# A hybrid conv/mLSTM/MoE layer: v projected token-major, a modulation unit moved, seven convolution taps in the chunk chains

## The chip, the cores and the metric

The kernel runs on one core of a Trainium2 chip, written at the level of engine instructions with semaphores. The metric is the device time of one execution in microseconds (us). Five instruction streams run side by side: TensorE (PE, matrix products into PSUM), VectorE (DVE), ScalarE (ACT), GpSimd (POOL) and SyncE (SP), which issues most of the transfers.

## The reference, cut to what matters

One trunk layer of a diffusion backbone for 128 context and 512 latent tokens, 640 together, with D = 1024. What the change touches is the first sub-layer:

```
shift1, scale1, gate1, shift2, scale2, gate2 = silu(cond) @ w_ada + b_ada
h = rms_norm(x) * (1 + scale1) + shift1
z = h @ w_in + b_in          # a, ga | q, k, v, o | gates i/f | g_ma, g_mb
u = a * sigmoid(ga);  u = depthwise_conv(u, w_dw (31 taps), b_dw)
br_a = silu(layer_norm(u)) @ w_conv_out
br_b = (sigmoid(o) * head_norm(bi_mlstm(q, k, v, i, f))) @ w_mlstm_out
x = x + gate1 * ((sigmoid(g_ma) * br_a + sigmoid(g_mb) * br_b) @ w_o)
x = x + gate2 * hier_moe(rms_norm(x) * (1 + scale2) + shift2)
```

The mLSTM has 4 heads of 128 channels and two directions, and reads v as tokens by channels. All products are in float32 by splitting: each operand is a high part (rounded) and a low part (the remainder), and three products high*high, low*high, high*low are summed.

## The kernel before, in words

**Units.** The work of the first sub-layer is a list of units (`units`, L77), each a weight chunk of 1 MB in one of four buffers (`RING`). Unit g uses buffer g % 4 of `w_raw` and `w_h`; `w_l` lies on `w_raw`, so the low part overwrites what was loaded. A unit of z holds 256 output channels, two tiles of 128 channels by 640 tokens. "ada" units are a piece of the modulation each, 16 small matmuls (L1243), and are needed only late, in the second sub-layer. The order is: eight early modulation units, ga0 a0 ada ga1 a1 ada, then v0 v1 k0 k1 q0 q1 gma0 to gma3 with an ada after each, o0 o1, gmb0 to gmb3, and the output projections.

**A unit's way.** SP (`block.sync`, L819) waits until the unit four back is done on TensorE (`chunk_used`), then issues the load. ScalarE rounds it into `w_h` (`raw_hi`, L1538), in its own program two units ahead of the evacuations. GpSimd subtracts, `w_l = w_raw - w_h` (L948), up to the first merge-gate unit; later ones are subtracted by VectorE. TensorE waits for that (`low_ready`) and runs `gemm` (L1021): 48 matmuls a tile, weights stationary, 320 tokens moving, two PSUM banks.

**v and k.** They come out with channels on the partitions. ScalarE adds the bias and stores them (`vt`, `kt`), TensorE turns each head (`turn_tokens`, five transposes at L956), ScalarE copies them to `vtok`, `ktok`. The small i/f gate product (`gate_groups`, L1104) is ahead of v, its sum (`gate_sum`, L1113) after v's first tile.

**VectorE.** In its own order it multiplies a by sigmoid(ga) (`conv_input`, L2080), runs 31 taps for each of four groups of channels (`conv_taps`, L2104; 128x640 each, the partial sum in PSUM banks 6 and 7), with the gate arithmetic (L2125, L2132 to L2154) between the third group and the fourth. The last `TAPS_LATE` = 4 taps of the fourth group don't use PSUM and are run one per step in the chunk chains. TensorE's `gates_turn` (L1129) needs banks 4 to 7 and waits for all taps that use PSUM (`conv_step`), behind two matmuls that keep its clock up (`keep_clock`).

**Chains.** Eight chains (head by direction) of five steps each are woven into the tiles of the gma units (`chain_hook`). At each step TensorE waits for VectorE's weighting (`p_done`) and for its update of the step before (`num_done`). VectorE goes through the steps one by one: weighting for the next step, in the backward chains four quarter-wide subtractions for the next gma unit (`low_part`, L2198), then a late tap if one is due, then the update of this step.

Of the kernel before, what the change touches and what calls it, by code (L numbers as in the profile page):

```python
# [10 lines left out]
P = 128  # L11
D = 1024
KT = D // P
TP, TL = 128, 512
T = TP + TL
NT = T // P
HALF = T // 2
H, HD = 4, 128
# [11 lines left out]
CAP = P  # L30
OVER = 9
HEAD = 10
TAPS_LATE = 4
PSUM_TAPS = (CK, CK, CK, CK - TAPS_LATE)
NB = NE + OVER
NS = NB + NB % 2
# [41 lines left out]
def units():  # L78

    u = [("mod", n) for n in range(NRAW_ADA)]  # L80
    ada = iter(range(8, 8 + NADA))

    def z(kind, n, with_ada=True):
        for i in range(n):
            u.append((kind, i))
            if with_ada and kind not in ("gmb",) or (with_ada and i < 2):
                k = next(ada, None)
                if k is not None:
                    u.append(("ada", k))

    for i in range(2):
        u.append(("ga", i))
        u.append(("a", i))
        u.append(("ada", next(ada)))
    for kind, n in (("v", 2), ("k", 2), ("q", 2), ("gma", 4), ("o", 2)):
        z(kind, n)
    for i in range(4):
        u.append(("gmb", i))
        k = next(ada, None)
        if k is not None:  # L100
            u.append(("ada", k))
    u += [("wc", 0), ("wm", 0), ("wc", 1), ("wm", 1)]
    u += [("wo", i) for i in range(4)]
    return u
# [10 lines left out]
def psum_tiles():  # L115

    out, by_unit = [], []
    for kind, i in UNITS:
        mine = []
        if kind == "mod" and i % 2:  # L120
            mine = [("mod", i // 2)]
        elif kind == "ada":
            mine = [("ada", i)]
        elif kind in ZKINDS:
            mine = [(kind, 2 * i), (kind, 2 * i + 1)]
            if kind == "v" and i == 0:
                mine = [("gate", 0)] + mine
        by_unit.append([(len(out) + n, *m) for n, m in enumerate(mine)])
        out += mine
    return out, by_unit  # L130
# [40 lines left out]
def build(nc, a, out):  # L171
# [98 lines left out]

    sgt = place("sgt", 40 * K, [P, 2, T])
    at = place("at", 45 * K, [P, 2, T])
    vt = place("vt", SG0, [P, 2, T])
    gz = place("gz", SG0 + 5 * K, [P, 6, T])

    sgb = place("sgb", 40 * K, [P, KT, T])
# [154 lines left out]
    pool_sum, POOL_SUM = consts, 18  # L431
    f_weighted, F_WEIGHTED = consts, 21
    f_scaled, F_SCALED = cs_done, 1

    VROWS = [(V_CTX, a["c_ctx"]), (V_C, a["c"][0]), (V_G1, a["norm1_g"][0]),
# [69 lines left out]
    def chunk_used(eng, g):  # L505

        kind, i = UNITS[g]
        if kind == "mod":
            eng.wait_ge(z_done, i // 2 + 1)
        elif TILES_OF[g]:  # L510
            eng.wait_ge(z_done, TILES_OF[g][-1][0] + 1)
        elif kind in ("wc", "wm"):
            eng.wait_ge(ab_done, 8 * (i + 1))
        else:
            eng.wait_ge(wo_done, NT * (i // 2 + 1))
# [397 lines left out]
    def _(pool):  # L913
# [22 lines left out]
        for g in range(NRAW_ADA, LOW_BY_DVE[0]):  # L936
            if g == UNIT_AT["k", 0]:

                pool.wait_ge(z_done, TILE_AT["gate", 0] + 1)
                pool.memset(gz[0:64, 5, :], 1.0).then_inc(consts, 1)  # L940
                pool.wait_ge(consts, 15)
                pool.memset(gz[0:32, 5, 0:T:P], 0.0).then_inc(consts, 1)
                pool.memset(gz[32:64, 5, P - 1:T:P], 0.0).then_inc(consts, 1)
                pool.wait_ge(consts, 17)
            if UNITS[g][0] == "ada" or g in EARLY_LOW:
                continue
            pool.wait_ge(hi_done, halved(g))
            pool.tensor_tensor(w_l[:, g % RING, :], w_raw[:, g % RING, :], w_h[:, g % RING, :].bitcast(F32),  # L948
                               SUB).then_inc(lo_done, 1)
# [4 lines left out]
    def _(pe):  # L954
# [153 lines left out]
        def gate_sum():  # L1108
# [4 lines left out]
                mm = pe.matmul(psum[:, 4 + q, 0:HALF], gsel[:, :], gz[:, 2, q * HALF:(q + 1) * HALF], start=True, stop=True)  # L1113
            mm.then_inc(wg_hi, 1)

        def turn_tokens(kind, h):

            pe.wait_ge(z_free, TILE_AT[kind, h] + 1)
            if (kind, h) == ("v", 0):
                pe.wait_ge(wg_lo, 2)  # L1120
            n = h if kind == "v" else H + h
            if n:
                pe.wait_ge(turn_free, n)
            src = vt[:, h % 2, :] if kind == "v" else kt[:, h, :]
            for t in range(NT):
                mm = turn(flat[:, 4 * 512 + t * P:4 * 512 + (t + 1) * P], src[:, t * P:(t + 1) * P])
            mm.then_inc(turn_done, 1)

        def gates_turn():  # L1129

            pe.wait_ge(gate_rows, 1)
            pe.wait_ge(turn_free, 2 * H)
            keep_clock(open_tile(TILE_AT["gma", 0]), 2)
            pe.wait_ge(conv_step, sum(PSUM_TAPS))
            for t in range(NT):
# [97 lines left out]
        for g, (kind, i) in enumerate(UNITS):  # L1233
# [15 lines left out]
            if kind == "v" and i == 0:  # L1249
                gate_groups()  # L1250
            for j in range(2):
                n = 2 * i + j
                hook = chain_hook(n) if kind == "gma" else None
# [6 lines left out]
                if (kind, n) == ("v", 0):  # L1260
                    gate_sum()
                if kind in ("v", "k") and n:
                    turn_tokens(kind, n - 1)
                if (kind, n) == ("k", 0):
                    turn_tokens("v", H - 1)
                if (kind, n) == ("q", 0):
                    turn_tokens("k", H - 1)
                if (kind, n) == ("o", 1):
# [124 lines left out]
        pe.wait_ge(hots, 1)  # L1393
        for n in range(2 * NT):
            if n == 0:
                pe.wait_ge(consts, 18)
# [135 lines left out]
    def _(act):  # L1532
# [46 lines left out]
            act.dma_start(cn0[:, ci % 2, HD:HD + 1], a["state_n"][0, 0, d, h].rearrange("(p o) -> p o", o=1)).then_inc(state_in[ci % 2], 16)  # L1579

        def turned(kind, h):
            n = h if kind == "v" else H + h
            act.wait_ge(turn_done, n + 1)
            src = flat[:, 4 * 512:4 * 512 + T].rearrange("p (t n) -> p t n", t=NT)
            dst = vtok[:, h, :, 0:HD] if kind == "v" else ktok[:, h, :, :]
            act.activation(dst, src, ACT.Copy).then_inc(turn_free, 1)

        def gates():

# [84 lines left out]
        def evacuate(tile, kind, i):  # L1674
# [31 lines left out]
            def z(dst, func, base, **more):  # L1706
                act.activation(halves(dst), pair(tile), func, bias=bias(base), **more).then_inc(z_free, 1)
# [11 lines left out]
            elif kind == "gate":  # L1719
                act.wait_ge(h_lo, KT)  # L1720
                act.activation(halves(gz[:, 2, :]), pair(tile), ACT.Copy).then_inc(z_free, 1)
                act.activation(vtok[:, :, :, HD], ones[:, 0:H * NT].rearrange("p (h t) -> p h t", h=H), ACT.Copy)
            elif kind == "v":
                if i >= 2:
                    act.wait_ge(turn_done, i - 1)
                z(vt[:, i % 2, :], ACT.Identity, V_BV)
                if i:
                    turned("v", i - 1)
                else:
                    act.wait_ge(wg_hi, 2)  # L1730
                    act.wait_ge(gsum_done, 1)
                    act.activation(halves(gz[0:64, 0, :]), psum[0:64, 4:6, 0:HALF], ACT.Identity, bias=gsum[:, 0:1])
# [1 line left out]
                                   bias=gsum[:, 1:2]).then_inc(wg_lo, 1)  # L1734
            elif kind == "k":
                z(kt[:, i, :], ACT.Identity, V_BK)
                turned("k", i - 1) if i else turned("v", H - 1)
                if i == 0:
                    gates()
            elif kind == "q":  # L1740
# [84 lines left out]
        for g, (kind, i) in enumerate(UNITS):  # L1825
# [7 lines left out]
                raw_hi(g + 2)  # L1833
            for tile, k, n in TILES_OF[g]:
                evacuate(tile, k, n)
            if ahead and kind == "ada":
                raw_hi(g + 2)
            if kind == "wc":
                raw_hi(g + 3)
# [709 lines left out]
```

## Time and profile before

| | us |
|---|---|
| three runs: median | 727.83 |
| lowest, highest | 724.93, 728.87 |
| the profiled execution | 725.11 |
| its span, first to last instruction | 723.3 |
| busy: TensorE, VectorE, ScalarE, GpSimd | 692.8, 526.7, 344.9, 211.9 |
| taps, 112 with PSUM source and target | 99.7, 0.890 each |
| mean granted TensorE clock | 0.986 |

Times in the rows are us from the span's start unless marked ns. A row of a timeline or of the chain has the start and the duration first; neighbouring instructions of one kind are merged (x48). A bracket at the end tells how long the engine was idle before it, and what ended that. Matmul records overlap, since they are pipelined; how far apart they start is read best from the chain, where durations add up.

### The profile page before, as it was taken

Reading aid. Unit: us, or ns where it says so; the run is one execution under the profiler, and the core shown is the slowest. Engines: PE = TensorE matmul, PEld = TensorE weight load, DVE = VectorE, ACT = ScalarE, POOL = GpSimd, SP = SyncE. Lnnn points to the kernel's source line nnn. Section 1 sums busy time; section 2 is a strip of 40 time slices with the busy share of each in tenths; the row PEclk is TensorE's granted clock in tenths of the full one; section 3 lists DMA queues with packets and bytes.
Section 4 is the critical chain, followed back from the end, with each engine's and each line's share of the span. In section 5 each row is a group of like instructions: output and inputs, shape, how many; then the busy total and the mean of one; then the engine's idle time right before and its main releaser. Section 6 shows DMA issues by size and latency. Waiting matters only on the chain.

```text
span 723.3 us, 11119 instructions
## 1 busy us (share of the span) xinstructions
PE 692.8 (96%) x4409; PEld 605.5 (84%) x4409; DVE 526.7 (73%) x782; ACT 344.9 (48%) x451; POOL 211.9 (29%) x89
## 2 busy tenths in 40 slices
PE   5899999999999999999999999999889999999985
PEld 2499989999898899999999998887368888887762
DVE  3547999999765665945456664556889899988977
ACT  4652232533333443456355121125477888778544
POOL 3004222222200000000000000000229999899575
PEclk9999999999999999999999999999699999999999
DMA  9954155555626446622324335276958999989865
GB/s 321 378 184 141 63 175 175 175 176 185 232 66 93 55 122 125 104 77 62 113 67 150 107 101 186 77 261 239 420 182 336 382 411 411 416 333 394 312 231 208
DMA packets 75607, 149.10 MB, mean 206 GB/s; under 512 B 11302, under 2 KB 54626, under 8 KB 68836
## 3 DMA queue, kind: packets, MB, share of 16 engines
q1 hardware_dynamic: 61572, 125.28, 50.8%
q10 hardware_dynamic: 10096, 12.63, 4.8%
q0 software_dynamic: 3888, 10.49, 4.2%
q8 instruction: 35, 0.57, 0.3%
q14 instruction: 16, 0.13, 0.1%
HBM read 138.29 MB, written 20.05 MB: 219 GB/s over the span
## 4 chain that ended last, share of the span: by engine, by line
PE 79%; DMA 8%; issue 4%; DVE 3%; POOL 3%; ACT 2%; ACTq 1%; POOLq 0%; DVEq 0%
PE psum L1021 37%; PE psum L1297 8%; PE psum L1339 8%; PE psum L956 4%; PE psum L520 3%; PE psum L521 3%; PE psum L526 3%; DMA down_raw<-in_w_e_down 2%; PE psum L1243 2%; PE psum L1173 2%; DMA w_raw<-in_w_ada 2%; DMA xg<-h_d,slot_b 1%; PE psum L1040 1%; PE psum L1175 1%; PE psum L1180 1%
## 5 line engine op out<-in xcount | busy, mean ns | idle before, releaser
L1021 PE MATMUL psum<-hh,w_h 128*128 128x320 f32 x608 | 144.6, 319 | 0.2 <-issue 0.2
L1021 PE MATMUL psum<-hh,w_l 128*128 128x320 f32 x608 | 138.6, 309 | 0.0
L1021 PE MATMUL psum<-hl,w_h 128*128 128x320 f32 x608 | 138.4, 309 | 0.0
L1021 PEld LDWEIGHTS psum<-hh,w_h 128*128 128x128 f32 x608 | 99.9, 188 | 5.9 <-issue 3.6
L2104 DVE SCALAR_TENSOR_TENSOR psum<-conv,taps,psum 128x640 f32<-128x640 f32 x112 | 99.7, 890 | 3.9
L1021 PEld LDWEIGHTS psum<-hl,w_h 128*128 128x128 f32 x608 | 101.6, 188 | 0.0
L1021 PEld LDWEIGHTS psum<-hh,w_l 128*128 128x128 f32 x608 | 101.5, 188 | 0.0
L704 POOL TENSOR_TENSOR ob<-obh,toff 128x260 bf16<-128x260 f32 x1 | 2.0, 1994 | 326.3 <-DVE obh L612 326.3
L738 POOL TENSOR_TENSOR down_l<-down_raw,down_h 128x2048 fp32r<-128x2048 f32 x16 | 87.8, 5488 | 18.8 <-ACT down_h L1856 18.5
L2394 DVE TENSOR_TENSOR w_l<-w_raw,w_h 128x2048 fp32r<-128x2048 f32 x26 | 76.8, 2956 | 11.1 <-ACT w_h L1862 11.1
L948 POOL TENSOR_TENSOR w_l<-w_raw,w_h 128x2048 fp32r<-128x2048 f32 x9 | 41.7, 4635 | 140.6 <-ACT w_h L1538 140.6
L1538 ACT ACTIVATE w_h<-w_raw 128x2048 fp32r<-128x2048 f32 x23 | 43.9, 1911 | 36.0 <-DMA w_raw<-in_w_in 20.7
L520 PE MATMUL psum<-w_h,xh 128*128 128x512 f32 x136 | 54.7, 402 | 0.0
L521 PE MATMUL psum<-w_h,xl 128*128 128x512 f32 x136 | 53.2, 391 | 0.0
L1862 ACT ACTIVATE w_h<-w_raw 128x2048 fp32r<-128x2048 f32 x26 | 49.1, 1919 | 5.5 <-DVE yy L2421 3.5
L1856 ACT ACTIVATE down_h<-down_raw 128x2048 fp32r<-128x2048 f32 x17 | 32.6, 1915 | 12.5 <-DMA down_raw<-in_w_e_down 12.5
L715 POOL DMA_INDIRECT xg<-h_d,slot_i x14 | 33.2, 2369 | 11.5 <-PE psum L956 7.2
L2267 DVE TENSOR_TENSOR w_l<-w_raw,w_h 128x2048 fp32r<-128x2048 f32 x13 | 29.7, 2282 | 5.3 <-ACT w_h L1538 5.3
L1339 PE MATMUL psum<-w_h,mh 128*128 128x512 f32 x80 | 31.1, 389 | 0.0
L1339 PE MATMUL psum<-w_l,mh 128*128 128x512 f32 x80 | 31.1, 389 | 0.0
L1339 PE MATMUL psum<-w_h,ml 128*128 128x512 f32 x80 | 31.1, 389 | 0.0
L520 PEld LDWEIGHTS psum<-w_h,xh 128*128 128x128 f32 x136 | 25.6, 188 | 5.0
(382 smaller groups left out, 1377.9 us busy)
## 6 DMA issues: line engine op xcount, KB each, us to landing
w_raw<-in_w_in SPq DMA_DIRECT2D x20, 1024.0 KB, 7.2
down_raw<-in_w_e_down SPq DMA_DIRECT2D x17, 1024.0 KB, 12.7
w_raw<-in_w_ada SPq DMA_DIRECT2D x16, 1024.0 KB, 9.6
w_raw<-in_w_e_gate SPq DMA_DIRECT2D x13, 1024.0 KB, 7.6
w_raw<-in_w_e_up SPq DMA_DIRECT2D x13, 1024.0 KB, 11.6
w_more<-in_w_ada SPq DMA_DIRECT2D x8, 1024.0 KB, 10.3
y_d<-yy ACTq DMA_DIRECT2D x15, 512.0 KB, 8.2
y_d<-in_x_sample SPq DMA_DIRECT2D x12, 512.0 KB, 8.2
```

Source lines behind the costliest of these rows:

```text
L520: pe.matmul(dst, lh, rh, start=(k == 0), stop=False)
L521: pe.matmul(dst, ll, rh, start=False, stop=False)
L715: pool.indirect_dma_start(out=xg[:, s, :], out_offset=None, in_=h2_d, in_offset=bass.IndirectOffsetOnAxis(ap=index, axis=0), bounds_check= ...
L738: pool.tensor_tensor(down_l[n][:, :], down_raw[n][:, :], down_h[:, s, :].bitcast(F32), SUB).then_inc(d_lo, 1)
L948: pool.tensor_tensor(w_l[:, g % RING, :], w_raw[:, g % RING, :], w_h[:, g % RING, :].bitcast(F32), SUB).then_inc(lo_done, 1)
L1021: mm = pe.matmul(psum[:, p + q, 0:HALF], w, r[:, k, q * HALF:(q + 1) * HALF], start=(k == 0 and x == 0), stop=(k == KT - 1 and x == 2))
L1297: mm = pe.matmul(psum[:, p + q, 0:HALF], w, r[:, 4 * br + k, q * HALF:(q + 1) * HALF], start=(k == 0 and x == 0), stop=(k == 3 and x == 2))
L1339: mm = pe.matmul(psum[:, wo_bank(n), :], l, r, start=(k == 0 and x == 0), stop=(k == KT - 1 and x == 2))
L1538: act.activation(w_h[:, g % RING, :], w_raw[:, g % RING, :], ACT.Copy).then_inc(hi_done, 1)
L1862: act.activation(w_h[:, 2 * s + c, :], raw_of(b, s, c), ACT.Copy).then_inc(e_hi, 1)
L2104: ins = dve.scalar_tensor_tensor(out=after, in0=src, scalar=w, in1=before, op0=MUL, op1=ADD)
L2394: dve.tensor_tensor(low_of(b, s)[:, c, :], raw_of(b, s, c), w_h[:, 2 * s + c, :].bitcast(F32), SUB).then_inc(e_lo, 1)
```

## The change

v is projected with the tokens stationary and 512 weight columns moving: five tiles of 128 tokens, one bank each, from the two v weight chunks at once. Its transposes go away, and its evacuation writes `vtok` directly. The bias is added there by five GpSimd operations from a broadcast row `bvb`, ahead of q's first low part, and the gate stage waits for them (`consts`, 18). The modulation units after v0 and v1 are gone from there; as all later ones move up in the list, the last two now stand behind o0 and o1, and the k units keep one each behind them. `TAPS_LATE` becomes 7, so the taps 5 to 7 of the fourth group are run in the second chain (steps 1 to 3 of it). ScalarE rounds the second v chunk in the middle of a1.

```diff
-TAPS_LATE = 4
+TAPS_LATE = 7
...
-    for kind, n in (("v", 2), ("k", 2), ("q", 2), ("gma", 4), ("o", 2)):
+    u += [("v", 0), ("v", 1)]
+    for kind, n in (("k", 2), ("q", 2), ("gma", 4), ("o", 2)):
         z(kind, n)
...
-            if kind == "v" and i == 0:
-                mine = [("gate", 0)] + mine
+            if kind == "v":
+                mine = [(kind, t) for t in range(NT)] if i else [("gate", 0)]
...
-    vt = place("vt", SG0, [P, 2, T])
+    bvb = place("bvb", SG0, [P, DI])
...
+        elif kind == "v":
+            eng.wait_ge(z_done, TILE_AT["v", NT - 1] + 1)
...
+            if g == UNIT_AT["q", 0]:
+
+                pool.wait_ge(gw_in, 32)
+                pool.wait_ge(z_free, TILE_AT["v", NT - 1] + 1)
+                for t in range(NT):
+                    v = vtok[:, :, t, 0:HD]
+                    ins = pool.tensor_tensor(v, v, bvb[:, :].rearrange("p (h n) -> p h n", h=H), ADD)
+                ins.then_inc(consts, 1)
...
+        def v_tokens(g):
+
+            low_ready(g)
+            low_ready(g + 1)
+            first = g % RING
+            for t in range(NT):
+                p = open_tile(TILE_AT["v", t])
+                for k in range(KT):
+                    l_hi, l_lo = hh[:, k, t * P:(t + 1) * P], hl[:, k, t * P:(t + 1) * P]
+                    w_hi, w_lo = (w[:, first:first + 2, k * 256:(k + 1) * 256] for w in (w_h, w_l))
+                    for x, (l, r) in enumerate(((l_hi, w_hi), (l_lo, w_hi), (l_hi, w_lo))):
+                        mm = pe.matmul(psum[:, p, :], l, r, start=(k == 0 and x == 0), stop=(k == KT - 1 and x == 2))
+                mm.then_inc(z_done, 1)
+                if t == 0:
+                    gate_sum()
...
-            pe.wait_ge(turn_free, 2 * H)
+            pe.wait_ge(turn_free, H)
+            pe.wait_ge(consts, 18)
...
-                if kind in ("v", "k") and n:
+                if kind == "k" and n:
                     turn_tokens(kind, n - 1)
-                if (kind, n) == ("k", 0):
-                    turn_tokens("v", H - 1)
...
+                act.dma_start(bvb[:, :], a["b_in"][0:1, C_V:C_V + DI].to_broadcast([P, DI])).then_inc(gw_in, 16)
             elif kind == "v":
-                if i >= 2:
-                    act.wait_ge(turn_done, i - 1)
-                z(vt[:, i % 2, :], ACT.Identity, V_BV)
-                if i:
-                    turned("v", i - 1)
-                else:
+                act.activation(vtok[:, :, i, 0:HD], psum[:, bank_of(tile), :].rearrange("p (h n) -> p h n", h=H),
+                               ACT.Copy).then_inc(z_free, 1)
+                if i == 0:
...
+                if (k, n) == ("a", 2):
+                    raw_hi(UNIT_AT["v", 1])
```

## Rows read from the trace of the kernel before

**Rows 1.** The page, first part: busy us, share of the span, instructions.
```profile
PE 692.8 (96%) x4409; PEld 605.5 (84%) x4409; DVE 526.7 (73%) x782; ACT 344.9 (48%) x451; POOL 211.9 (29%) x89
```

**Rows 2.** Chain of waits in order of time, v: start, us, what.
```profile
97.73 7.24 PE psum L1021 x48
...
104.97 1.08 PE psum L1113 x4
...
113.09 0.55 PE psum L956 x5
...
130.00 1.00 PE psum L1243 x16
```

**Rows 3.** The same chain, start of the gate stage.
```profile
195.41 0.81 PE psum L956 x7
```

**Rows 4.** Timeline of VectorE from 60 to 196 us.
```profile
102.54 4.16 DVE L2080 TENSOR_TENSOR conv<-at,sgt 128x79 f32<-128x79 f32 x2
...
127.28 0.81 DVE L2125 SCALAR_TENSOR_TENSOR gz<-gz 64x640 f32<-64x640 f32 x1
...
156.61 1.85 DVE L2132 SCALAR_TENSOR_TENSOR gz<-gz 64x640 f32<-64x640 f32 x1
...
164.48 0.82 DVE L2142 TENSOR_TENSOR gz<-gz 64x640 f32<-64x640 f32 x1
...
169.30 0.93 DVE L2101 TENSOR_SCALAR psum<-conv,taps,vcol 128x640 f32<-128x640 f32 x1
...
193.39 0.88 DVE L2104 SCALAR_TENSOR_TENSOR conv<-conv,taps,psum 128x640 f32<-128x640 f32 x1
```

**Rows 5.** Timeline of GpSimd, three of its nine subtractions of weights.
```profile
101.85 4.60 POOL L948 TENSOR_TENSOR w_l<-w_raw,w_h 128x2048 fp32r<-128x2048 f32 x1 [14.13 <-ACT w_h L1538]
...
153.15 4.63 POOL L948 TENSOR_TENSOR w_l<-w_raw,w_h 128x2048 fp32r<-128x2048 f32 x1 [11.73 <-ACT w_h L1538]
169.41 4.64 POOL L948 TENSOR_TENSOR w_l<-w_raw,w_h 128x2048 fp32r<-128x2048 f32 x1 [11.62 <-ACT w_h L1538]
```

**Rows 6.** Chain of waits, output projection (512 moving columns, tokens stationary).
```profile
441.65 54.43 PE psum L1339 x240
```

**Rows 7.** Timelines of SP and ScalarE: one weight chunk's load and its rounding.
```profile
162.22 0.37 SPq L819 DMA_DIRECT2D w_raw<-in_w_in  x1
...
167.41 1.92 ACT L1538 ACTIVATE w_h<-w_raw 128x2048 fp32r<-128x2048 f32 x1 [3.22 <-DMA w_raw<-in_w_in]
```

**Rows 8.** Timeline of VectorE in the first two chains.
```profile
205.57 0.88 DVE L2104 SCALAR_TENSOR_TENSOR conv<-conv,taps 128x640 f32<-128x640 f32 x1
206.37 0.35 DVE L2234 SCALAR_TENSOR_TENSOR cn<-cn,decay,psum 128x129 f32<-128x129 f32 x1
...
220.61 0.35 DVE L2234 SCALAR_TENSOR_TENSOR cn<-cn,decay,psum 128x129 f32<-128x129 f32 x1 [0.23 <-PE psum L1180]
221.30 0.29 DVE L2237 TENSOR_TENSOR num<-psum,inter 128x129 f32<-128x129 f32 x1 [0.34 <-ACT inter L1624]
221.51 0.68 DVE L2198 TENSOR_TENSOR w_l<-w_raw,w_h 128x512 fp32r<-128x512 f32 x1
```

**Rows 9.** Chain of waits, modulation unit behind the second chain.
```profile
221.45 1.00 PE psum L1243 x16
```

**Rows 10.** Chain of waits, last modulation unit, behind the last chain.
```profile
295.08 1.00 PE psum L1243 x16
```

**Rows 11.** Stretches: us, busy (x) PE PEld DVE ACT POOL, PEclk, DMA share, GB/s.
```profile
510.00:511.50 1.50, 0.00 (x0) 0.00 (x0) 1.26 (x7) 1.50 (x2) 0.00 (x0) 1.00 1.01 412
...
525.00:525.50 0.50, 0.50 (x2) 0.28 (x1) 0.50 (x1) 0.00 (x0) 0.00 (x0) 0.77 1.07 434
...
691.00:692.00 1.00, 0.03 (x1) 0.06 (x1) 1.00 (x3) 0.27 (x1) 0.69 (x2) 1.00 0.72 131
...
695.00:696.00 1.00, 1.00 (x4) 0.74 (x3) 0.00 (x0) 0.00 (x0) 0.70 (x2) 0.55 0.95 369
...
719.00:720.00 1.00, 0.00 (x0) 0.00 (x0) 0.73 (x2) 0.20 (x1) 0.00 (x0) 0.90 0.73 295
```

More of the change, by code:

```diff
@@ L430, in build @@
     f_st = sem("f_st")
-    pool_sum, POOL_SUM = consts, 18
-    f_weighted, F_WEIGHTED = consts, 21
+    pool_sum, POOL_SUM = consts, 19
+    f_weighted, F_WEIGHTED = consts, 22
     f_scaled, F_SCALED = cs_done, 1
@@ L1114, in gate_sum @@
             mm.then_inc(wg_hi, 1)
+        def v_tokens(g):
[12 more added lines that the diff above has]
+                    gate_sum()
         def turn_tokens(kind, h):
             pe.wait_ge(z_free, TILE_AT[kind, h] + 1)
-            if (kind, h) == ("v", 0):
+            if h:
+                pe.wait_ge(turn_free, h)
+            else:
                 pe.wait_ge(wg_lo, 2)
[L1121 to L1124, printed above, removed]
+            src = kt[:, h, :]
             for t in range(NT):
@@ L1248, in _ @@
             hi, lo = w_h[:, g % RING, :], w_l[:, g % RING, :]
-            if kind == "v" and i == 0:
-                gate_groups()
+            if kind == "v":
+                if i:
+                    v_tokens(g - 1)
+                else:
+                    gate_groups()
+                continue
             for j in range(2):
@@ L1259, in _ @@
                 gemm(TILE_AT[kind, n], w(hi), w(lo), hook)
-                if (kind, n) == ("v", 0):
-                    gate_sum()
-                if kind in ("v", "k") and n:
+                if kind == "k" and n:
                     turn_tokens(kind, n - 1)
-                if (kind, n) == ("k", 0):
-                    turn_tokens("v", H - 1)
                 if (kind, n) == ("q", 0):
@@ L1395, in _ @@
             if n == 0:
-                pe.wait_ge(consts, 18)
+                pe.wait_ge(consts, 19)
             mm = pe.matmul(psum[:, 6, 0:2 * NS], oa[:, n // NT, n % NT, :], ob[:, n // NT, n % NT, :, :],
@@ L1581, in turned @@
         def turned(kind, h):
-            n = h if kind == "v" else H + h
-            act.wait_ge(turn_done, n + 1)
+            act.wait_ge(turn_done, h + 1)
             src = flat[:, 4 * 512:4 * 512 + T].rearrange("p (t n) -> p t n", t=NT)
-            dst = vtok[:, h, :, 0:HD] if kind == "v" else ktok[:, h, :, :]
-            act.activation(dst, src, ACT.Copy).then_inc(turn_free, 1)
+            act.activation(ktok[:, h, :, :], src, ACT.Copy).then_inc(turn_free, 1)
         def gates():
@@ L1736, in evacuate @@
                 z(kt[:, i, :], ACT.Identity, V_BK)
-                turned("k", i - 1) if i else turned("v", H - 1)
+                if i:
+                    turned("k", i - 1)
                 if i == 0:
@@ L1835, in _ @@
                 evacuate(tile, k, n)
-            if ahead and kind == "ada":
+                if (k, n) == ("a", 2):
+                    raw_hi(UNIT_AT["v", 1])
+            if ahead and kind == "ada" and g + 2 != UNIT_AT["v", 1]:
                 raw_hi(g + 2)
```

## The prediction

> **What bounds the kernel now.** I read the page's busy times first. TensorE is busy 692.8 us of 723.3 [rows 1], so a microsecond taken out of its stream counts unless another engine then holds it up. Next I read the chain of waits in order of time, from the v projection to the chunk chains. TensorE runs through v, k and q without a hole and comes to the gate transposes at 195.41 [rows 2, 3]. Those are behind a wait for VectorE's convolution taps, so the third view is VectorE's timeline. From 60 us on it is back to back, and its last tap ahead of the gates ends at 193.39 + 0.88 = 194.27 [rows 4]. The reader is to see that two engines arrive there within 1.2 us of each other. Whatever TensorE saves ahead of the gates counts only as far as VectorE also comes earlier.
>
> The fourth view, GpSimd's timeline beside VectorE's, decides the case. At 102.54 two small products of 128x79 take 4.16 us together. They start inside GpSimd's subtraction at 101.85 and end when that is over (106.45) [rows 4, 5]. At 156.61 an operation of 64x640 takes 1.85 us where the like one at 127.28 took 0.81; it starts inside the subtraction of 153.15, which ends at 157.78 [rows 4, 5]. Both have two SBUF inputs. The taps, with one input in PSUM, keep their pace throughout. So VectorE's two-SBUF operations stand still while GpSimd subtracts. The Trainium skill (SBUF — State Buffer, Who interferes with whom) says the same: such an instruction contends with a GpSimd instruction that reads SBUF, and the loser waits out the whole instruction. The gate arithmetic between 156.61 and 169.30 consists of such operations, and the following subtraction starts at 169.41, just after it [rows 4, 5].
>
> **v on TensorE.** From 97.73 to 131.0 the trace holds four tiles of 48 matmuls, the gate sum of 1.08, three transposes of 0.55 and two modulation units of 1.00; a fourth transpose comes in k [rows 2]. The new form is 5 x 24 = 120 matmuls of 512 columns. The output projection has this form: 240 in 54.43, so 0.227 us each [rows 6], and 27.2 us. With the gate sum it is 28.3 against 33.3, so 5.0 less, and 5.5 with the fourth transpose. Of this only 1.0 is the wider matmul and 2.2 the transposes; 2.0 is modulation that is merely done later. TensorE would be ready for the gates at 195.4 - 5.5 = 189.9.
>
> The Trainium skill (TensorE: Matmul & The Clock Gate, Back-to-back issue gap) gives N/2.4 + 2.5 ns for one matmul after another, by which 192 of 320 columns and 120 of 512 would differ by only 0.2 us, an estimate that speaks against this part. The trace shows about 11 ns more than that for both forms, so the wide one does win its 1.0. With the sum below it makes no difference, since TensorE waits for VectorE anyway.
>
> **What the earlier TensorE triggers.** A weight buffer is free when its unit is done. The load goes out then, ScalarE rounds it, GpSimd subtracts. For the unit done at 162.2 that was a load at 162.22, rounding at 167.41, subtraction at 169.41, so 7.2 us after the end of the unit [rows 5, 7]. All this now comes 5.5 us earlier: the k unit ends at 156.7 and the subtraction stands at 163.9 to 168.5, inside the gate arithmetic. The one of 153.15 comes to 147.7 and gives back the 1.04 it cost. Then VectorE reaches the operation of 164.48 at 163.44, finishes it at about 164.2 and stands until GpSimd is done, 4.6 us. Net 3.6 later: gate arithmetic over at 172.9 instead of 169.30.
>
> **Three taps out of this stretch.** From 169.30 to 194.27 are 27 taps, 0.924 apart [rows 4]; three fewer are 2.8. VectorE ends at 194.27 + 3.6 - 2.8 = 195.1. TensorE, there since 189.9, stands for 5.2 us and goes on at about 195.2, where it went on before at 195.4. Term one: 0 (from -4.7, if nothing collides and VectorE ends at 190.5, to +0.5).
>
> **The taps in the second chain.** Taps 5 to 7 fall into steps 1 to 3 of the backward chain, beside the subtractions for the next weight unit, ahead of VectorE's update for which the next step on TensorE waits. A tap there costs 0.80 (205.57 to 206.37) [rows 8]. VectorE idles there for 0.23 and 0.34, its last subtraction ends at 221.51 + 0.68 = 222.19 [rows 8], and TensorE wants it at 221.45 + 1.00 = 222.45 [rows 9]. So 2.4 less 0.6 of idle time and 0.3 of slack: 1.6 us, which TensorE stands. Bounds: 0, if TensorE's stream covers them as it did in the first chain, and 2.4. I take 1.6, from the rows of that very place.
>
> **Modulation units.** Both taken out ahead of v come back among the o units. A unit is 1.00 [rows 10], TensorE has no hole there, so 2.0 (bounds 2.0 and 2.4). The weights of the second o unit then have their buffer free only when the last merge-gate unit ends. By 7.2 + 4.6 at most they are ready 11.8 after it, and are wanted after two tiles, transposes and a modulation, some 16 us after. Covered; without that cover a late load would be paid one for one.
>
> **Clock.** A stand of 5.2 us is new. From 510.0 to 511.5 TensorE did nothing and the granted clock was still 1.00; after that it was at 0.50 until about 525.2, in 525.0 to 525.5 it is 0.77 [rows 11]. In the other place work resumed at the very end of 691 to 692 (0.03 us busy), and by 695 to 696 the clock (0.55) was just coming back, after 4 us of work [rows 11]. At the end of the kernel TensorE has been idle for several us when it falls within 719 to 720 (0.90) [rows 11]. So after 5.2 us it should be at the lower level (1.2 of 2.4 GHz) when the gates begin. Dense work restores it in about 4 us, and the gate transposes are thin, so I take 4.8 us at half rate: 2.4 lost. Bounds: 0 if it never falls, 6.7 if it stays low for 13.4, as from about 511.8 to 525.2.
>
> **Edits with one cover each.** The five bias additions on GpSimd are 512 columns of its 2048-column pass, so 5 x 1.16 = 5.8 us (estimate from 4.64 [rows 5]), at about 138 to 144, when GpSimd has nothing else and VectorE is on PSUM taps: 0. Uncovered they would push q's subtraction. Both v halves must be split before v starts. The second one's buffer is free one unit, one modulation and the gate product ahead, 17 us against 11.8: 0. SP is held at the k load until all of v is done (126.0 instead of 113.1); k's second unit is wanted at 141.9 and ready at 137.8: 0, 4 us to spare. ScalarE loses four evacuations of v; it is not on the path. The bias broadcast and its DMA issue: 0.
>
> **Sum.** 0 + 1.6 + 2.0 + 2.4 = +6.0 us on the profiled execution's 725.1, so 731.1. That execution is the lower end of the three runs; their median is 727.8, and I put the change on the median: 733.8.
>
> **Rivals.** (B) As above, but the clock holds, as it still did through the first 1.5 us of the stand at 510 [rows 11]: +3.6, 731.4. Against it speaks the length, 5.2 us. It is on the line between slower and no change. (C) The subtraction doesn't meet the gate arithmetic, because the load lands over 4 us later or GpSimd gets no turn between VectorE's operations: VectorE ends at 190.5, TensorE hardly stands, -4.7 + 1.6 + 2.0 = -1.1, 726.7. Against it: the window is 12 us wide, and at 102 and 156 the collision is in the trace. (D) Faster: VectorE is free as in C, the taps vanish in the second chain as they did in the first (the first chain's taps left no hole on TensorE), and most of the 2.0 is lost in gaps. That gives -4.7 to -3.7, about 723.5. It decides for this side as soon as the last of 24 taps ends before 190.6. (E) The clock stays low for 13 us, as after 511.5: 3.6 + 6.7 = +10.3, 738.1. That TensorE isn't faster with the wide form at all would move only its arrival (by 1 us), not the sum.
>
> **Chances.** Forecast 0.50, B 0.16 (half of it on either side of the line), C 0.16, D 0.10, E 0.08. A measurement tells a change of about 0.5%, 3.6 us, from none. Slower 0.50 + 0.08 + 0.08 = 0.66, same 0.08 + 0.16 = 0.24, faster 0.10. The range from 725.0 to 738.5 leaves out D and the worst of E.
>
> **What would show it.** In the new profile: v's matmuls 0.227 apart and TensorE at the end of v near 126; a gate operation of VectorE of over 4 us near 164, beside a GpSimd subtraction; the last tap ahead of the gates near 195; TensorE idle for about 5 us from 190, PEclk at 0.5 when it resumes; about 1.5 us of stand in the second chain. The prediction is wrong if the gate operations keep their 0.82 (C), if the granted clock stays at 1.00 (B), or if a new wait shows up in the v or o units.

## The result and the profile after

The changed kernel takes 733.11 us (median of 22 runs, 725.49 to 737.19) where the kernel before took 727.31 (22 runs beside it). By the medians it is slower by 5.8 us. Two of its 22 runs, of 736.67 and 737.19, count as slow, and the ratio is formed from the other 20 (their median is 732.8): 1.0064, with a 95% interval of 1.0046 to 1.0082, which is 4.7 us (3.3 to 6.0). So it is slower, clear of noise, by some 5 to 6 us. Three of the 20 runs (725.49, 725.80, 726.72) lie below the median of before; more on them under e2. The profiled execution took 734.65 us, its span is 732.8, and its mean granted clock 0.976 (before: 0.986).

The first part of the page, then its clock row, answer to [rows 1]:

```profile
PE 694.4 (95%) x4317; PEld 601.5 (82%) x4317; DVE 527.3 (72%) x782; ACT 342.2 (47%) x448; POOL 216.9 (30%) x94
...
PEclk9999999999789999999999999999799999999998
```

TensorE is as busy as before. The dip of the clock in slices 11 and 12 (of 18.3 us each) is new. It lies where the gates are. The timeline of TensorE shows where v begins and where k begins behind it, which answers to [rows 2]:

```profile
98.52 0.50 PE L1138 MATMUL psum<-w_h,hh 128*128 128x512 f32 x1
...
126.98 0.45 PE L1032 MATMUL psum<-hh,w_h 128*128 128x320 f32 x2
```

So v takes 28.5 us; the forecast was 28.3. The wait list of TensorE from 130 to 225 us (engine, line, what it waited for: us in total, times, longest), then the chain of waits at the gates, behind the second and the last chain, and in the o units, which answer to [rows 3, 9, 10]:

```profile
PE psum L967 <- DVE conv L2130: 4.9, 1, 4.9
```

```profile
195.73 1.73 PE psum L967 x7
...
227.73 1.00 PE psum L1270 x16
...
301.41 1.00 PE psum L1270 x16
...
318.01 1.00 PE psum L1270 x16
...
335.46 1.00 PE psum L1270 x16
```

TensorE arrives 4.9 us early and then stands until VectorE's last tap. The same seven gate instructions that took 0.81 us before [rows 3] now take 1.73. VectorE's timeline shows why the tap isn't earlier; the rows answer to [rows 4]:

```profile
157.44 0.81 DVE L2158 SCALAR_TENSOR_TENSOR gz<-gz 64x640 f32<-64x640 f32 x1
...
165.16 0.81 DVE L2171 TENSOR_TENSOR gz<-gz 64x640 f32<-64x640 f32 x1
166.01 4.87 DVE L2172 CAST rsplit<-gz 64x640 fp32r<-64x640 f32 x1
...
173.47 0.93 DVE L2127 TENSOR_SCALAR psum<-conv,taps,vcol 128x640 f32<-128x640 f32 x1
...
194.79 0.88 DVE L2130 SCALAR_TENSOR_TENSOR conv<-conv,taps,psum 128x640 f32<-128x640 f32 x1
```

And GpSimd's timeline beside it, which answers to [rows 5]:

```profile
139.06 5.80 POOL L954 TENSOR_TENSOR vtok<-vtok,bvb 128x512 f32<-128x512 f32 x5
148.65 4.63 POOL L959 TENSOR_TENSOR w_l<-w_raw,w_h 128x2048 fp32r<-128x2048 f32 x1 [3.78 <-ACT w_h L1565]
165.91 4.63 POOL L959 TENSOR_TENSOR w_l<-w_raw,w_h 128x2048 fp32r<-128x2048 f32 x1 [12.64 <-ACT w_h L1565]
```

The subtraction takes its turn at 165.91, inside the last gate operation ahead of the cast, and the cast stands until it is over. VectorE's timeline of before has the same cast at its full pace:

```profile
166.22 0.49 DVE L2146 CAST rsplit<-gz 64x640 fp32r<-64x640 f32 x1
```

The operation that took 1.85 us at 156.61 before [rows 4] now takes 0.81, since the earlier subtraction has moved away from it.

The granted clock, in stretches around the stand (columns as in [rows 11]):

```profile
191.00:192.00 1.00, 0.00 (x0) 0.00 (x0) 0.95 (x2) 0.00 (x0) 0.00 (x0) 1.00 0.90 284
192.00:193.00 1.00, 0.00 (x0) 0.00 (x0) 0.95 (x2) 0.00 (x0) 0.00 (x0) 1.00 1.08 386
193.00:194.00 1.00, 0.00 (x0) 0.00 (x0) 0.96 (x2) 0.00 (x0) 0.00 (x0) 0.50 1.95 752
...
196.00:206.00 10.00, 10.00 (x44) 8.42 (x44) 0.71 (x7) 0.63 (x2) 0.00 (x0) 0.50 0.42 144
206.00:207.00 1.00, 1.00 (x8) 1.00 (x7) 0.00 (x0) 0.00 (x0) 0.00 (x0) 0.67 0.00 0
207.00:208.00 1.00, 1.00 (x10) 1.00 (x10) 0.00 (x0) 0.19 (x1) 0.00 (x0) 1.00 0.00 0
```

The clock falls after some 2 us of the stand and stays at the lower level (1.2 of 2.4 GHz) until about 206.7, 11 us after work resumed. In the trace of before it is at 1.00 throughout the same stage:

```profile
195.00:203.00 8.00, 7.95 (x62) 6.77 (x61) 0.71 (x7) 1.34 (x4) 0.00 (x0) 1.00 0.91 281
```

From the start of the gates to VectorE's first chain product (called the gate stage from here on) there are now 12.92 us (195.73 to 208.65), before 8.00 (195.41 to 203.41). The first chain product in VectorE's timeline, before and after:

```profile
203.41 0.29 DVE L2185 TENSOR_TENSOR pt<-st,wt 128x128 f32<-128x128 f32 x1 [4.71 <-ACT st L1659]
```

```profile
208.65 0.29 DVE L2211 TENSOR_TENSOR pt<-st,wt 128x128 f32<-128x128 f32 x1 [7.17 <-ACT st L1684]
```

**Where the 9.5 us of the two spans went.** The start of the kernel is 0.85 us later in this execution (the modulation unit ahead of v begins at 95.22, before at 94.37); that isn't the change. Gates without it: 195.73 - 0.85 - 195.41 = -0.5. Gate stage: +4.9. From the first chain product to the modulation unit behind the second chain 19.08 against 18.04: +1.0. From there to the one behind the last chain: +0.05. From there to the first gmb unit 35.05 against 32.85: +2.2. The rest: +1.0, of which 0.8 lies behind the output projection (228.0 us against 227.2), in a part that the change doesn't touch; in the traces of the experiments below that part took 225.7 to 232.8 us. The sum is 9.5. The medians differ by 5.8 only: this execution lies 1.5 above its median, and the one of before 2.2 below.

### The profile page after: what moved, and what is told of

It is laid out like the page before. It is cut to its first block, busy times and chain, and to the rows that moved or that the text cites. A ratio compares the mean times of both kernels' runs of the same rounds, so it can differ in the third digit from the quotient of the medians.

```text
span 732.8 us, 10931 instructions
## 1 busy us (share of the span) xinstructions
PE 694.4 (95%) x4317; PEld 601.5 (82%) x4317; DVE 527.3 (72%) x782; ACT 342.2 (47%) x448; POOL 216.9 (30%) x94
## 4 chain that ended last, share of the span: by engine, by line
PE 58%; DVE 21%; DMA 8%; issue 5%; POOL 4%; SPq 2%; ACT 2%; POOLq 0%; DVEq 0%
PE psum L1032 20%; DVE psum L2130 13%; PE psum L1324 8%; PE psum L1366 7%; DMA down_raw<-in_w_e_down 4%; PE psum L523 3%; PE psum L524 3%; PE psum L529 3%; PE psum L967 3%; DMA w_more<-in_w_ada 2%; DMA xg<-h_d,slot_b 2%; PE psum L1200 1%; PE psum L1051 1%; SPq L822 1%; POOL down_l L741 1%
## 5 line engine op out<-in xcount | busy, mean ns | idle before, releaser
L1032 PE MATMUL psum<-hh,w_h 128*128 128x320 f32 x544 | 130.1, 320 | 0.2 <-issue 0.2
L1032 PE MATMUL psum<-hl,w_h 128*128 128x320 f32 x544 | 124.4, 310 | 0.0
L1032 PE MATMUL psum<-hh,w_l 128*128 128x320 f32 x544 | 124.4, 310 | 0.0
L2130 DVE SCALAR_TENSOR_TENSOR psum<-conv,taps,psum 128x640 f32<-128x640 f32 x109 | 97.0, 890 | 3.8
L1032 PEld LDWEIGHTS psum<-hh,w_h 128*128 128x128 f32 x544 | 89.7, 189 | 5.0 <-issue 3.1
L1032 PEld LDWEIGHTS psum<-hl,w_h 128*128 128x128 f32 x544 | 91.5, 189 | 0.0
L1032 PEld LDWEIGHTS psum<-hh,w_l 128*128 128x128 f32 x544 | 91.4, 189 | 0.0
L2420 DVE TENSOR_TENSOR w_l<-w_raw,w_h 128x2048 fp32r<-128x2048 f32 x26 | 75.0, 2888 | 11.4 <-ACT w_h L1888 11.4
L2293 DVE TENSOR_TENSOR w_l<-w_raw,w_h 128x2048 fp32r<-128x2048 f32 x13 | 29.7, 2283 | 7.5 <-ACT w_h L1565 7.5
```

Of the source, the lines that this page charges most:

```text
L1032: mm = pe.matmul(psum[:, p + q, 0:HALF], w, r[:, k, q * HALF:(q + 1) * HALF], start=(k == 0 and x == 0), stop=(k == KT - 1 and x == 2))
L2130: ins = dve.scalar_tensor_tensor(out=after, in0=src, scalar=w, in1=before, op0=MUL, op1=ADD)
L2420: dve.tensor_tensor(low_of(b, s)[:, c, :], raw_of(b, s, c), w_h[:, 2 * s + c, :].bitcast(F32), SUB).then_inc(e_lo, 1)
```

## The experiments

Theory A is the one of the forecast: TensorE's gain ahead of the gates is real but ends in a wait for VectorE, which GpSimd's subtraction makes 4.4 us late; the stand costs clock besides; the second chain and the o units cost 1 and 2 us. Against it stand: the gates are late for another reason (R1); the clock is a symptom and costs nothing (R2); the loss lies in the order of the modulation units (R3). All times are medians. The ratios are to the kernel before, run beside each, and are not quotients of the medians: for one pair of kernels the two can differ by 1 to 2 us, so where a difference matters both are given. To compare gates between traces, the start of each is aligned at the modulation unit ahead of v.

**e1: the subtraction waits until the gate arithmetic is over.**

```diff
+            if g == UNIT_AT["q", 1]:
+                pool.wait_ge(gate_max, 1)
```

> The changed kernel, but GpSimd waits with the weight subtraction of the second q unit until VectorE's gate arithmetic is done (gate_max). Theory A (VectorE's cast at 166.0 took 4.87 us because GpSimd held what both share): the cast is back at 0.49, the last tap ahead of the gates comes 4.4 us earlier than 195.7, at about 191.3, TensorE (ready at 190.8) hardly stands, the granted clock stays at 1.00, and the 4.9 us that the gate stage lost to the clock come back too: 724 to 726 us, against 733.1 for the change and 727.3 for before. Rival B (the delay of the cast has another cause, or the time was lost elsewhere): no change, 733. A delayed subtraction is ready at about 173.8 where TensorE wants it at 174.9; if that fails, up to 1 us of stand ahead of the second q unit.

725.86 us, ratio 0.9986 (0.9965 to 1.0007): 7.2 us less than the changed kernel by the medians, 5.7 by the ratios. VectorE's timeline, then GpSimd's:

```profile
165.21 0.49 DVE L2174 CAST rsplit<-gz 64x640 fp32r<-64x640 f32 x1
...
189.61 0.88 DVE L2132 SCALAR_TENSOR_TENSOR conv<-conv,taps,psum 128x640 f32<-128x640 f32 x1
```

```profile
168.44 4.65 POOL L961 TENSOR_TENSOR w_l<-w_raw,w_h 128x2048 fp32r<-128x2048 f32 x1 [15.91 <-DVE gz L2182]
```

The cast is back at 0.49, the last tap ends at 190.5, the gates begin at 190.54 (aligned 5.3 earlier than before), TensorE's wait is 0.2, the clock stays at 1.00, and the gate stage takes 8.2. One wait on an engine off the path removes both terms: R1 is out.

**e2: the changed kernel with its stand filled, 22 clock-keeping matmuls instead of 2.**

```diff
-            keep_clock(open_tile(TILE_AT["gma", 0]), 2)
+            keep_clock(open_tile(TILE_AT["gma", 0]), 22)
```

> The changed kernel, with 22 in place of 2 clock-keeping matmuls in TensorE's stand ahead of the gates (20 more at 0.213 are 4.3 us, inside the stand of 4.9). VectorE is untouched, so the gates start where they did, at 195.7. Theory A (the low clock after the stand cost 4.9 us in the profiled execution): PEclk stays at 1.00, from the gate stage's start to the first chain's first product 8.0 us instead of 12.9, and 728 to 730 us. Rival B (the stage is bound by latencies, the clock costs little): under 1 us gained, 732 to 733.

730.33 us, ratio 1.0039 (1.0023 to 1.0055): 2.8 us less than the changed kernel by the medians, 1.8 by the ratios, whose intervals overlap. The stretches of its trace:

```profile
194.00:196.00 2.00, 2.00 (x11) 0.88 (x9) 1.93 (x3) 0.00 (x0) 0.00 (x0) 1.00 1.11 437
196.00:198.00 2.00, 1.27 (x13) 0.79 (x12) 0.95 (x2) 0.00 (x0) 0.00 (x0) 1.00 0.88 266
198.00:200.00 2.00, 2.00 (x23) 1.86 (x21) 0.17 (x2) 0.00 (x0) 0.00 (x0) 1.00 1.31 464
```

The gates begin when VectorE lets them, at the same aligned time as in the changed kernel (195.0 against 194.9), and the stage takes 8.2 us instead of 12.9. So the clock is a cost of its own (R2 is out): 4.7 us in the traces, 1.8 to 2.8 over the runs. The runs are what counts, and e8 and e11 below show the same with intervals that lie apart.

Of the 22 runs of the changed kernel, four with a mean clock of 0.983 to 0.987 took 725.5 to 730.8 us, and those at 0.974 to 0.981 took 732 or more. The clock alone doesn't explain them: three of the four (725.5 to 726.7) lie below every run of e2 (728.3 to 732.3), whose mean clock was 0.981 to 0.987, and are as low as e1's. It would fit if the subtraction missed the gate arithmetic in them, as in rival C; there is no trace of these runs, so this is not shown.

In the trace of e2 it isn't the cast that stands (it is at 0.49) but a small operation of 128x64 with two inputs ahead of it; in the changed kernel that one took 0.21 us. GpSimd's timeline, then VectorE's:

```profile
165.92 4.94 POOL L959 TENSOR_TENSOR w_l<-w_raw,w_h 128x2048 fp32r<-128x2048 f32 x1 [11.75 <-ACT w_h L1565]
```

```profile
165.55 0.82 DVE L2168 TENSOR_TENSOR gz<-gz 64x640 f32<-64x640 f32 x1
166.30 4.63 DVE L2170 TENSOR_TENSOR stacked<-ident 128x64 fp32r<-128x64 f32 x1
...
170.86 0.81 DVE L2171 TENSOR_TENSOR gz<-gz 64x640 f32<-64x640 f32 x1
```

VectorE loses 4.4 us there (4.63 less 0.21), as much as at the cast in the changed kernel.

**e3: the two modulation units put back ahead of k, behind both v units.**

```diff
-    u += [("v", 0), ("v", 1)]
+    u += [("v", 0), ("v", 1), ("ada", next(ada)), ("ada", next(ada))]
```

> The changed kernel with the two modulation units put back ahead of k, both behind v, so that none stands among the o units. Theory A (ahead of the gates they are free, since TensorE stands there, among the o units they cost 2.2 us): gates start at the same time, the stand is 2.9 instead of 4.9 us, the o stage is 2.2 us shorter: 731 us if the clock still falls, 726 if the shorter stand keeps it up (it fell 2.2 us into the stand). Rival B (modulation costs the same in both places): no change, 733.

A miss: 736.76 us, ratio 1.0137 (1.0112 to 1.0163). The wait list:

```profile
PE psum L1032 <- POOL w_l L959: 10.0, 1, 10.0
```

With two units more in between, k0's chunk falls into the buffer of v0 (g % 4), which token-major v keeps until its last matmul: the load goes out at 127.06, the low part is ready at 138.8. The order of the units is bound to the ring of four. R3 isn't tested by this run; e13 comes nearest to it.

**e4: the kernel before with seven late taps, nothing else.**

```diff
-TAPS_LATE = 4
+TAPS_LATE = 7
```

> The kernel before with one part of the change alone, 7 late taps instead of 4. TensorE is bound by its own stream ahead of the gates there (VectorE was done 1.1 us before it), so three taps fewer gain nothing, and in the second chain they cost 1.0 us (as measured in the changed kernel's trace) to 1.6 (as forecast): ratio to before 1.001 to 1.002, 728.3 to 728.9. Rival B (the taps ahead of the gates are on the path in the kernel before): up to 2.8 us faster, 724.5 to 725.5.

727.92 us, ratio 0.9997 (0.9976 to 1.0019). VectorE is done with the taps 3 us early, the gates don't move (TensorE isn't there yet), and the modulation unit behind the second chain comes 1.0 later relative to the start. That is the price of the three taps in the chain by itself; the runs don't resolve it (expected were 728.3 to 728.9).

**e5: e1, and the late taps in forward chains alone**; four fall into the first chain then, three into the third.

```diff
-            TAPS_IN.append(min(TAPS_IN[-1] + (1 if n % NT else 0), TAPS_LATE))
+            TAPS_IN.append(min(TAPS_IN[-1] + (1 if n % NT and n // NT % 2 == 0 else 0), TAPS_LATE))
```

> The changed kernel with GpSimd's wait for the gate arithmetic as in e1_hold, and the late taps allowed in the forward chains only: four in the first chain, three in the third, where VectorE idles 0.6 to 0.8 us in each step. Theory A (the taps in the backward chain cost 1.0 us because VectorE is full there): the second chain ends 1.0 us earlier than in e1_hold, the third is no longer than before (its modulation unit 24.3 us after that of the second), 724.9 us against 725.9 of e1_hold, ratio to before about 0.997. Rival B (a late tap costs the same wherever it stands, because it is ahead of an update that TensorE waits for): as e1_hold, 725.9.

726.65 us, ratio 0.9992 (0.9969 to 1.0014). From the first chain product to the unit behind the second chain the trace shows 18.0 us as before, not 19.0: in the forward chains, which have no subtractions, the taps cost nothing. From there to the unit behind the last chain it is 73.7 us as in the changed kernel. In the runs it isn't seen: 724.9 was expected.

**e7: the changed kernel with the two modulation units behind q1 instead of o0 and o1**, to fill the stand with useful work.

```diff
         z(kind, n)
+        if kind == "q":
+            u += [("ada", next(ada)), ("ada", next(ada))]
```

> The changed kernel with both modulation units that stood among the o units put behind the last q unit, right ahead of the gates' stand, where no weight buffer is held up (behind v the buffers were: e3_mod_back stood 10.0 us for k's weights). Theory A (they are free there since TensorE stands, and cost 2.2 us among the o units): the gates start at the same 195.7, the stand is 2.9 us instead of 4.9, the o stage 2.2 us shorter: 731 us, or 728 if the clock doesn't fall in the shorter stand (it fell 2.2 us into it). Rival B: no change, 733.

A miss again, 744.78 us, ratio 1.0230 (1.0208 to 1.0252). TensorE's timeline behind the q units:

```profile
190.57 2.89 PE L1272 MATMUL psum<-w_raw,cs 128*32 128x256 f32 x48
...
208.28 1.04 PE L980 MATMUL psum<-onesb,identb 128*128 128x512 bf16 x2 [14.81 <-POOL w_l L961]
```

The first merge-gate chunk now falls into q1's own buffer: its load can't go out before 190.68, and the low part is ready at 208.2.

**e8: e1 with four late taps**, so that VectorE is late by work and not by a collision.

```diff
-TAPS_LATE = 7
+TAPS_LATE = 4
```

> e1_hold with 4 late taps instead of 7. Theory A (VectorE is what the gates wait for): last tap ahead of the gates 2.8 us later (193.3), TensorE stands about 2.5 us there, the second chain costs nothing: +2.8 - 1.0 = +1.8 to e1_hold's 725.9, so 727.7; up to 2 us more if the clock falls in the stand. Rival B (TensorE's own stream sets the gates' start): -1.0, 724.9.

730.57 us, ratio 1.0047 (1.0029 to 1.0066). TensorE waits 3.1 us and the gates begin at 192.50 (aligned 2.4 earlier than before). But the clock falls all the same, later:

```profile
192.00:194.00 2.00, 1.50 (x16) 1.34 (x17) 0.44 (x1) 0.00 (x0) 0.00 (x0) 1.00 1.00 389
194.00:196.00 2.00, 2.00 (x13) 1.86 (x13) 0.14 (x2) 0.00 (x0) 0.00 (x0) 0.63 0.71 198
196.00:198.00 2.00, 2.00 (x7) 1.44 (x6) 0.57 (x7) 0.00 (x0) 0.00 (x0) 0.50 1.36 497
...
200.00:202.00 2.00, 2.00 (x12) 2.00 (x12) 0.00 (x0) 0.62 (x2) 0.00 (x0) 0.67 0.00 0
```

The gate stage takes 11.0 us instead of 8.0. A stand of 3.1 us costs 3 us of clock behind it, and with gates that come 2.4 us earlier than before the kernel is still slower than before. Expected were 727.7 us, up to 729.7 with the clock; the 3 us are more than I allowed for it.

**e9: e8 with the two modulation units behind q1**, meant as the v form by itself: the same edit as in e7.

> The v part alone, as near as the buffers let it be: v token-major with GpSimd's bias, GpSimd's wait as in e1_hold, but 4 late taps as before and the two modulation units behind the last q unit, so still ahead of the gates. Theory A: TensorE would be ready 3.5 us earlier than before, VectorE only 1.0 (the collision of 156.6 is gone), so the gates start about 2 us earlier than before (VectorE done at 193.3) and nothing is given back later: 725.3 to 725.8, ratio 0.997 to 0.998. Rival B (the saving on TensorE counts in full): 723.8. Rival C (token-major v gains nothing): 727.3.

741.04 us, ratio 1.0193 (1.0165 to 1.0222). The same stand, 14.9 us behind the low part of the first merge-gate chunk, so v by itself wasn't measured in run time. What v gives is read from the traces instead: TensorE reaches the gates at 190.8 in the changed kernel and at 189.4 in e8, aligned 190.0 and 189.9, against 195.4.

**e10: one modulation unit behind q1.** The first merge-gate chunk then falls into the buffer of a modulation unit.

```diff
         z(kind, n)
+        if kind == "q":
+            u.append(("ada", next(ada)))
```

> The changed kernel with ONE modulation unit moved from behind o0 to behind q1, ahead of the gates, where its chunk falls in the buffer of an earlier modulation unit. If the stand ahead of the gates is VectorE's (my theory), the unit fills 1.0 us of it: the gates stay at 195.7, the stand is 3.9 us instead of 4.9, and the o stage is 1.1 us shorter: 731.5 to 732.5 us, or less where the shorter stand also spares part of the low clock. If TensorE's own stream set the gates, they would move to 196.7 and the time would stay at 733.1.

736.41 us, ratio 1.0119 (1.0090 to 1.0148), a miss for another reason. TensorE's wait list, then ScalarE's timeline:

```profile
PE psum L980 <- POOL w_l L961: 5.9, 1, 5.9
```

```profile
191.85 0.38 ACT L1739 ACTIVATE modrow<-psum 128x256 f32<-128x256 f32 x1 [0.24 <-PE psum L1272]
192.13 1.90 ACT L1567 ACTIVATE w_h<-w_raw 128x2048 fp32r<-128x2048 f32 x1
```

The load went out at 176.62, but ScalarE rounds a chunk two units ahead in its own program, and that place is now behind the evacuation of a unit that itself stands behind q1. A moved unit moves the rounding of the next but one with it.

**e13: e10 with that rounding ahead of q1's evacuations.**

```diff
+            if (kind, i) == ("q", 1):
+                raw_hi(UNIT_AT["gma", 0])
...
-            if ahead and kind == "ada" and g + 2 != UNIT_AT["v", 1]:
+            if ahead and kind == "ada" and g + 2 not in (UNIT_AT["v", 1], UNIT_AT["gma", 0]):
```

> One modulation unit moved behind q1 as before, and the first merge-gate chunk, which ScalarE rounded only behind that unit's evacuation (at 192.1, so TensorE stood 5.9 us on it), is rounded ahead of q1's evacuations. The chunk lands near 182, its low part is ready near 190, so the new stand goes. If the stand ahead of the gates is VectorE's: gates at VectorE's last tap, about 195.7 less a start offset, stand 3.8 us, o stage 1.1 us shorter than in the changed kernel, 731 to 732.5 us. If something else in the moved unit costs (its load queue, its bank), gates later than VectorE's last tap and 733 us or more.

The trace does as expected. The stand is VectorE's again and shorter by the unit:

```profile
PE psum L969 <- DVE conv L2134: 3.5, 1, 3.5
```

The gates begin at 195.66, the unit cost nothing there, the gate stage takes 11.1 instead of 12.9 us, and the o stage is 1.1 shorter. At the end of the output projection this trace is 3.4 us ahead of the changed kernel's (501.69 against 504.81, started 0.25 later). The runs don't confirm it: 733.25 us, ratio 1.0074 (1.0045 to 1.0102), with six runs from 727.9 to 736.3. Behind the projection this execution needed 232.8 us where that of the changed kernel needed 228.0, in a part that no edit touches. The other traces needed 225.7 to 230.0 us there. So the position of one unit is worth 3 us in the trace, and its worth in run time stays open.

**e11: e8 with 14 clock-keeping matmuls.**

```diff
-            keep_clock(open_tile(TILE_AT["gma", 0]), 2)
+            keep_clock(open_tile(TILE_AT["gma", 0]), 14)
```

> The held subtraction and four late taps, with 14 clock-keeping matmuls ahead of the gates instead of 2. They end about 3 us after TensorE's arrival, so within VectorE's delay. If the 3.0 us that the stage from the gates to the first chain product took longer with two of them is the clock alone: gates at the same 192.5, granted clock 1.00, the stage 8.0 us, 727.0 to 728.2 us. If it is something else (the order of taps and gates), it stays at 11 us and 730.6.

728.57 us, ratio 1.0001 (0.9981 to 1.0021), against 1.0047 (1.0029 to 1.0066) for e8: 2.0 us less by the medians, 3.3 by the ratios, and the intervals lie apart. The gates begin where they did in e8 (aligned 0.35 later), so the difference lies behind them. The stage takes 9.7 us, not the 8.0 expected; with 0.8 us of stand left the clock falls for a shorter time:

```profile
197.00:198.00 1.00, 1.00 (x11) 1.00 (x10) 0.00 (x0) 0.00 (x0) 0.00 (x0) 1.00 0.63 185
198.00:199.00 1.00, 1.00 (x6) 0.32 (x5) 0.71 (x7) 0.00 (x0) 0.00 (x0) 0.88 0.92 290
...
202.00:203.00 1.00, 1.00 (x8) 1.00 (x8) 0.00 (x0) 0.63 (x2) 0.00 (x0) 0.91 0.00 0
```

**e12: e5 once more**, the best version by its trace.

> The best version so far once more, for a narrower interval: held subtraction, late taps in forward chains alone. From the first run's 0.9992 and its trace (gates 4.9 us earlier than before, second chain as before, o stage 2.2 later): 725 to 727 us, ratio 0.996 to 1.000. If the gain of the held subtraction is real only in the one execution of the trace: ratio over 1.000.

725.64 us, ratio 0.9984 (0.9964 to 1.0004). With e5 (0.9992) and e1 (0.9986) that is three sessions on the same side, each with an interval that still touches 1. Some 1 us faster than the kernel before is likely and not shown. Faster than the changed kernel is shown, by 6.5 to 7.5 us by the medians of the three and 5.2 to 5.8 by their ratios.

e5 and e12 are one kernel, and their traces differ at the clock: in e5 it stayed at 1.00 behind a stand of 0.3 us and the gate stage took 8.2 us, in e12 it fell behind a stand of 0.6 us and the stage took 9.5. So one execution doesn't tell what the clock costs in another.

## Why the prediction was right, and where it was off

The forecast was 733.8 (725.0 to 738.5); measured 733.1. The difference of the medians was forecast as +6.0 and came out as +5.8 (+4.7 by the ratio). That the two agree to 0.2 us is in part luck: in the two traces the same terms, the gates included, add up to 7.7 us (-0.5, +4.9, +1.0, +0.05, +2.2) and not to 6.0, and the runs show less than the traces. The mechanism, TensorE's gain ending in a longer wait for a VectorE that GpSimd holds up, with the clock behind it, is the one that e1 and e2 show.

- **v on TensorE: as forecast.** 28.5 us (forecast 28.3), with matmuls that start 0.227 us apart as in the output projection [rows 6], at 1.00 of the clock; and the arrival at the gates is 190.0 (189.9).
- **The collision: as forecast, except for which operation stands.** I named the two-input operation of 164.48. The subtraction came 2.0 us later than forecast (165.91 for 163.9; 0.85 of that is the later start), let that one and two more pass, and caught the cast, which has one SBUF input: 4.87 instead of 0.49, so 4.4 us where I had 4.6. The 1.04 given back at the earlier place is there too. The net of 3.6 was forecast, and 173.47 - 0.85 - 169.30 = 3.3 came out. My rule "two SBUF inputs" was too narrow, and it had called the whole stretch from 156.61 such operations, though the cast and four small copies in it read one input. The length came out right because either operation waits for the same end, as e2 shows, where another one stood and 4.4 us were lost too. The Trainium skill (SBUF — State Buffer, Who interferes with whom) lists casts among the operations that can enter a two-port mode and then contend with GpSimd, and says that whoever issues first has the shared pair for the whole instruction. The trace agrees in its times: the subtraction runs from 165.91 to 170.54, and the cast that began behind it ends at 170.88; the mode itself is in no row.
- **Three taps out, gates where they were: as forecast.** Last tap over at 195.67 - 0.85 = 194.8 (195.1), gates -0.5 against 0. e1 shows the other side of it: without the collision -5.3, rival D's condition met and its time not: of D's other assumptions (chain covered, modulation lost in gaps) none held, and the kernel is 1 us ahead of before, not 4. It is rival C's case, and C's time of 726.7 is near the 725.9 measured.
- **The second chain: mis-sized.** Forecast 1.6, measured 1.0, in the changed kernel and in e4 alone. VectorE is back to back there, and TensorE waits once. VectorE's timeline, then TensorE's wait list from 215 to 360 us:

```profile
221.60 0.88 DVE L2130 SCALAR_TENSOR_TENSOR conv<-conv,taps 128x640 f32<-128x640 f32 x1
...
226.51 0.89 DVE L2130 SCALAR_TENSOR_TENSOR conv<-conv,taps 128x640 f32<-128x640 f32 x1
...
227.57 0.29 DVE L2263 TENSOR_TENSOR num<-psum,inter 128x129 f32<-128x129 f32 x1
```

```profile
PE psum L1200 <- DVE num L2263: 1.0, 1, 1.0
```

  The wait is for the update of 225.51, behind two of the three taps: 2 x 0.80 less 0.57 of idle time makes the 1.0. The third tap (226.51) lies ahead of the last step's update (227.57 to 227.86), and TensorE goes on to its modulation unit at 227.73 without that one. I had priced all three taps against the end of the last subtraction.
- **Modulation among the o units:** 2.2 for 2.0. No weight was late.
- **Clock: this term was mis-sized, too.** It fell earlier than I took it to (some 2 us into the stand) and came back 11 us after work resumed, not 4: near the length of rival E. In the trace it cost 4.9, where the forecast had 2.4 and E 6.7. Over the runs it cost 1.8 to 2.8 (the changed kernel less e2). I had drawn the 4 us from the second place of [rows 11]; the first one, 13.4 us low, was the better likeness of its length, but not of its cost.
- **Covers:** the bias additions at 139.06 to 144.86, as forecast, ahead of everything that wants GpSimd; v's second chunk, k's and the o units' weights made no wait.

In the profiled execution rival B (the clock holds) is out by the stretches, C and D by the cast; whether C held in the three fastest runs of the changed kernel is not known. What stays open besides: why the same stand costs 4.9 us in one trace and 1.8 to 2.8 over the runs, and what moving a unit into the stand gives in run time.

## What to carry to other kernels

When two engines arrive at a join within a microsecond of each other, a gain on one of them is worth what the other one lets through: work out the second engine's arrival with every instruction whose place the edit moves, those on an engine off the path included. An idle time that is new can cost twice, as it did here and in e8, once as itself and once as the clock behind it; where it can't be filled with useful work, cheap matmuls can hold the clock: they gave 1.8 to 2.8 us in the changed kernel, and took e8's ratio of 1.0047 to 1.0001 in e11. Before a unit is moved in a ring of buffers, write down whose buffer each later chunk falls into, when that is freed, and where in its own program each helper engine prepares it: three edits here failed on the first question and a fourth on the last.

## What the runs showed of the hardware that was not expected

- A cast from SBUF to SBUF (64x640, one input) stands for the whole of a GpSimd subtraction: 4.87 us instead of 0.49, and so in three traces more (4.80 in e7 and in e10, 4.85 in e13). In e2 and e3 the subtraction came in earlier, and a two-input operation of 128x64 ahead of the cast stood in its place, 4.63 and 4.64 us instead of 0.21. Alone the cast takes 0.49 us where a two-input operation of that size takes 0.82.
- The granted clock answers a stand late and in different ways. After 4.9 us it had fallen during the stand and was low for 13.7 us in all; after 3.1 us (e8) it fell 2 us into the following work and was low for some 7, after 3.5 (e13) 1.4 us into it and for some 7; after 0.8 (e11) and 0.6 (e12) it fell too, for 3 to 4 us within the gate stage, while after 0.7 (e2, behind 22 clock-keeping matmuls), 0.3 (e5) and 0.2 (e1) it stayed at 1.00. So the length of the stand alone doesn't settle it.
